# Input layer in three products of high and low parts, cache sums by additions of halves over two tiles

## The chip, the cores and the metric

The kernel runs on one core of a Trainium2 chip. What counts is the device time in microseconds of one execution, as the median of a few runs. A core has TensorE (in the profile PE, its weight loads PEld), VectorE (DVE), ScalarE (ACT), GpSimd (POOL) and SyncE (SP, a queue that only starts DMAs here). They run side by side and meet only at semaphores. A matmul writes PSUM; the other operands lie in SBUF.

## What is computed

One inference step of a decoder of two layers, for a prompt of 512 tokens and 8 samples of 4 tokens that share all weights. Only the beginning of layer 0 matters here:

```
h  = rmsnorm(x)                                # 544 tokens, 1024 channels
z  = h @ w_in                                  # 15 blocks of 128 columns: pooling u, queries q, six key/value parts, gates
u  -> trailing means over 2/4/8/16 positions, minus the token, a small linear map per group
compressed caches, for each of 8 samples:      # past of 4096 rows, keys and values
    sums over 16 rows -> means of 32 rows at stride 16 -> @ w_ck, @ w_cv
```

After that come compressed, selected and windowed attention, an output projection, cross-attention and a feed-forward part, and the second layer, which the change leaves as they are.

## The kernel before

All tensors are laid out with channels on the 128 partitions; `x`, `h` (8 chunks of 128 x 544) and `z` (`big`, 22 chunks) stay in SBUF. The 544 tokens are taken in two halves of 272 columns, since a PSUM accumulator `accp[q]` is two banks. There are four accumulators, used in turn; `FIRST` (lines 113 to 122) is the order in which the steps of the input stage take them: `in m` (one block of 128 output columns of the input layer), `mean b` (the means of sample b: eight matmuls whose results go to `meant`), `cmp b` (the linear map on them), `pool c`. Before, `mean b` follows `in 2b+1`, and `cmp b` follows `in 2b+2`.

Two ways of multiplying are in the kernel. `plain` (line 1687) multiplies in float32: 16 matmuls for one block, which the profile shows as 32 records. `chunk` (line 1698) takes both operands apart into a high part in the format fp32r and a rest, and adds three products: 48 matmuls for one block. For it ScalarE copies a block of weights into `whi` (`w_hi`, line 716; two buffers in turn, so that of block b waits until block b-2 is used) and VectorE subtracts it from the weights in place (`w_lo`, line 1206). The input layer uses `plain`; all the large layers behind it use `chunk`.

Weights come through a ring `wring` of four blocks of 512 KB that SyncE loads (line 516), each as soon as the block four before it is used. The past of the compressed caches comes through a ring `cring` of four tiles of 1 MB (128 partitions x 2048, 16 rows of 128 channels each on a partition): 32 tiles, four for each sample (keys in two tiles, then values in two). GpSimd starts them as indirect DMAs (`tile`, line 568, issued at line 581), each as soon as VectorE has used the tile before it in its place (`sub_ready`). The page numbers that these DMAs need are made by VectorE (line 1143) out of a constant. VectorE sums each tile over its 16 rows with one reduction (line 1257) into `subs`; `mean b` of TensorE waits for the sums of sample b.

Between the samples VectorE copies a chunk of `z` into `ext` (lines 1261 and 1262), GpSimd adds up the trailing windows over it (line 618: one, two, three and four additions for the four groups, each 128 x 665 to 679, and a small correction at line 624) and VectorE subtracts the token (lines 1268 and 1270, `pool_d`). In GpSimd's own order the windows of group 0 come after tile 3, of group 1 after tile 9, of group 2 after tile 15 and of group 3 after tile 21; the tiles behind them are issued only then. ScalarE empties each accumulator (`evict`, line 792). Before the tiles, VectorE works out a softplus for the second layer with a chain of small instructions (lines 1230 to 1246). The stage ends with the four `pool` steps and `cmp 7`, after which small preparations for the prompt's attention follow (lines 1276 to 1333).

## Time and profile before

| | |
|---|---|
| median of 3 runs | 1954.94 us (1949.24 to 1956.05) |
| the profiled execution | 1953.7 us, of it span 1951.9 us |
| PE busy | 1792.9 us, 92% of the span |
| DVE busy | 957.5 us, 49% |
| ACT busy | 695.0 us, 36% |
| POOL busy | 200.4 us, 10% |
| DMA | 254.73 MB, mean 131 GB/s |

How to read the rows below: times are in microseconds from the start of the span. A row of the timeline is the start, the duration, the engine, the line of the kernel, the operation, what is written and read, and how many instructions were merged; in brackets stands for how long the engine had been idle before it, and what released it. TensorE pipelines its matmuls, so its durations overlap slightly. A busy share is an average, so what bounds a stage has to be read in that stage.

### The profile page before, as it was taken

What the parts mean: (1) busy time and instruction counts of PE and PEld (TensorE: products, weight loads), DVE (VectorE), ACT (ScalarE), POOL (GpSimd) and SP (SyncE); (2) the same over time, 40 slices, a digit from 0 to 9 for tenths busy, and PEclk for the clock granted to TensorE, in tenths of its full rate; (3) what the DMA queues carried; (4) which work ended last, traced back from release to release, by engine and by line L of the source; (5) the groups of instructions that cost most, each with busy time, mean ns of one, the idle gap of its engine ahead of it and who ended that gap; (6) DMA issues with size and microseconds to landing.
All of it is one profiled execution on the core that took longest, in us unless ns stands there. A gap on an engine that the chain in (4) does not pass through costs nothing.

```text
span 1951.9 us, 31793 instructions
## 1 busy us (share of the span) xinstructions
PE 1792.9 (92%) x13495; PEld 1633.2 (84%) x13495; DVE 957.5 (49%) x1296; ACT 695.0 (36%) x1159; POOL 200.4 (10%) x198
## 2 busy tenths in 40 slices
PE   5997667789999989999999899799999899999996
PEld 3786444569896989999999898798969899999996
DVE  6895565453844264444422483838342644444223
ACT  2112454354624342222222316545243422222221
POOL 1431000322211100000000002022011000000000
PEclk9998799999999999999999899899999899999998
DMA  6898001873545212222222122245452122222221
GB/s 230 315 360 322 1 1 66 342 294 130 185 161 227 67 54 89 91 89 86 83 90 89 63 81 79 88 169 185 152 227 70 51 90 91 87 86 83 90 90 65
DMA packets 59654, 254.73 MB, mean 131 GB/s; under 512 B 10224, under 2 KB 10624, under 8 KB 45904
## 3 DMA queue, kind: packets, MB, share of 16 engines
q1 hardware_dynamic: 40320, 135.39, 21.6%
q0 software_dynamic: 14656, 109.53, 14.2%
q10 hardware_dynamic: 4576, 8.34, 1.2%
q8 instruction: 78, 1.28, 0.3%
q14 instruction: 24, 0.20, 0.0%
HBM read 244.89 MB, written 12.68 MB: 132 GB/s over the span
## 4 chain that ended last, share of the span: by engine, by line
PE 80%; DVE 11%; ACT 4%; DMA 3%; issue 2%; POOL 1%; SPq 0%; DVEq 0%; ACTq 0%; POOLq 0%
PE ps L1671 77%; PE ps L1988 2%; DVE big L1257 1%; DVE small L1343 1%; ACT work L863 1%; DVE work L1353 1%; DVE wring_r L1210 1%; ACT whi_r L723 1%; DMA work<-in_memv 1%; DVE work L1165 1%; ACT work L918 1%; DMA big<-in_slck,idx 1%; DVE x L1170 1%; DVE ps L1342 1%; DMA big<-in_mem 1%
## 5 line engine op out<-in xcount | busy, mean ns | idle before, releaser
L1671 PE MATMUL ps<-work_r,whi_r 128*128 128x272 f32 x4352 | 758.7, 291 | 31.5 <-ACT work_r L735 16.3
L1671 PEld LDWEIGHTS ps<-work_r,whi_r 128*128 128x128 f32 x4352 | 631.0, 190 | 43.8 <-issue 28.1
L723 ACT ACTIVATE whi_r<-wring 128x1024 fp32r<-128x1024 f32 (+1 forms) x232 | 242.5, 1045 | 784.8 <-PE ps L1671 783.6
L1671 PE MATMUL ps<-work_r,wring_r 128*128 128x272 f32 x2432 | 511.2, 291 | 0.0
L1210 DVE TENSOR_TENSOR wring_r<-wring,whi_r 128x1024 fp32r<-128x1024 f32 (+1 forms) x232 | 281.2, 1212 | 419.0 <-ACT whi_r L723 418.9
L1671 PEld LDWEIGHTS ps<-work_r,wring_r 128*128 128x128 f32 x2432 | 386.3, 191 | 0.0
L1671 PE MATMUL ps<-mc_r,whi_r 128*128 128x272 f32 x1216 | 246.4, 288 | 0.0
L598 POOL TENSOR_TENSOR sums<-sums 128x544 f32<-128x544 f32 (+1 forms) x60 | 83.6, 1394 | 1091.1 <-ACT sums L677 1089.7
L1671 PE MATMUL ps<-big_r,whi_r 128*128 128x272 f32 (+1 forms) x960 | 193.9, 287 | 0.0
L1671 PEld LDWEIGHTS ps<-mc_r,whi_r 128*128 128x128 f32 x1216 | 189.1, 188 | 0.2
L1671 PEld LDWEIGHTS ps<-big_r,whi_r 128*128 128x128 f32 x960 | 151.4, 189 | 0.6 <-DVE wring_r L1210 0.4
L1671 PE MATMUL ps<-mc_r,wring_r 128*128 128x272 f32 x704 | 147.7, 288 | 0.0
L1671 PE MATMUL ps<-work,wring 128*128 128x272 f32 x480 | 119.0, 409 | 6.7 <-DVE work L1160 6.7
L1257 DVE TENSOR_REDUCE big<-mc 128x128 f32<-128x2048 f32 x32 | 115.6, 3681 | 10.7 <-DMA mc<-in_cmpk,idx 7.8
L1671 PEld LDWEIGHTS ps<-work,wring 128*128 128x128 f32 x480 | 95.2, 200 | 27.8 <-issue 7.4
L1671 PEld LDWEIGHTS ps<-mc_r,wring_r 128*128 128x128 f32 x704 | 110.7, 189 | 0.0
L1550 DVE TENSOR_TENSOR kstore<-ps,rinv 128x544 f32<-128x544 f32 x44 | 31.9, 724 | 153.8 <-PE ps L1671 153.8
L1545 DVE TENSOR_TENSOR big<-ps,rinv 128x544 f32 (+1 forms) x44 | 31.9, 724 | 112.1 <-PE ps L1671 112.0
L1671 PE MATMUL ps<-sums,cst 128*128 128x272 f32 (+1 forms) x176 | 53.5, 437 | 19.1 <-DMA cst<-in_const 13.5
L1904 PEld LDWEIGHTS ps<-cst,work 128*128 128x128 f32 x160 | 18.5, 149 | 58.0 <-DVE work L1353 55.4
L1904 PE MATMUL ps<-cst,work 128*128 128x128 f32 x160 | 29.0, 313 | 37.7 <-DVE work L1353 37.7
L1671 PE MATMUL ps<-work,big 128*64 128x128 f32 (+3 forms) x552 | 60.5, 350 | 0.2 <-DMA mc<-in_memv 0.2
(309 smaller groups left out, 1896.7 us busy)
## 6 DMA issues: line engine op xcount, KB each, us to landing
wring<-w_ffn SPq DMA_DIRECT2D x88, 512.0 KB, 3.5
wring<-w_down SPq DMA_DIRECT2D x32, 512.0 KB, 3.5
mc<-in_memk POOLq DMA_DIRECT2D x12, 1024.0 KB, 9.3
wring<-w_w_out SPq DMA_DIRECT2D x16, 512.0 KB, 3.8
wring<-w_mk SPq DMA_DIRECT2D x16, 512.0 KB, 3.5
wring<-w_mv SPq DMA_DIRECT2D x16, 512.0 KB, 3.5
wring<-w_xq SPq DMA_DIRECT2D x16, 512.0 KB, 3.5
wring<-w_xo SPq DMA_DIRECT2D x16, 512.0 KB, 3.6
```

The lines of the kernel that those rows point to most:

```text
L598: pool.tensor_tensor(ssum[:, 0:wd], sq[:, 0, 0:wd] if c == 1 else ssum[:, 0:wd], sq[:, c % 2, 0:wd], ALU.add).then_inc(S("sq_summed"), 1)
L723: act.activation(dst, src, ACT.Copy).then_inc(S("w_hi"), 1)
L863: act.activation(pp[:, u % 2, g, 0:n], ps[:, 2 * (u % 2) + g, 0:n], ACT.Exp, bias=pst[:, u % 2, 1, g:g + 1], scale=SC, accum_out=pst[:, u ...
L918: act.activation(piece, piece, ACT.Exp, bias=sst[:, 3 * hb + 2, 1:2], scale=SC, accum_out=sxs[:, k:k + 1]).then_inc(S("sx_exp"), 1)
L1165: dve.tensor_tensor(y[:, c, :], y[:, c, :], rinv[:, :], ALU.mult).then_inc(S("y_scaled"), 1)
L1210: dve.tensor_tensor(lo, src, F(hi), ALU.subtract).then_inc(S("w_lo"), 1)
L1257: dve.tensor_reduce(subs[:, n % 8, :], src.rearrange("p (r c) -> p c r", r=SUB), AXX, ALU.add).then_inc(S("sub_ready"), 1)
L1545: dve.tensor_tensor(halves(hid[j]), accp[g % 4], halves(rinv[:, :]), ALU.mult).then_inc(drained[g % 4], 1)
L1550: dve.tensor_tensor(halves(uprow[:, j, :]), accp[g % 4], halves(rinv[:, :]), ALU.mult).then_inc(drained[g % 4], 1)
L1671: return pe.matmul(out, lhsT, rhs, start=start, stop=stop, **kw)
L1904: last = pe.transpose(ps[:, 4 + g, k * P:k * P + P], pp[:, u % 2, g, k * P:k * P + P], ident)
L1988: last = pe.transpose(ps[:, j, r * P:r * P + P], kt_[:, at:at + P], ident)
```

## The change

The input layer goes through three products of high and low parts, as the other layers do. The sum over 16 rows becomes four additions of halves, each over two tiles at once, in place in the ring. The order of `FIRST`, the place of the pooling buffer `ext` and the places of a few small loads and chains follow from that.

```diff
     for m in range(NIN):
         FIRST.append(("in", m))
-        if m % 2 == 1:
-            FIRST.append(("mean", m // 2))
-        elif m >= 2:
+        if m % 2 == 0 and m:
+            FIRST.append(("mean", m // 2 - 1))
+        elif m >= 3:
             FIRST.append(("cmp", m // 2 - 1))
+    FIRST.append(("cmp", 6))
     FIRST.append(("mean", 7))
-SPLIT = [b for name, (b0, k, _) in WSEG.items() if name not in ("w_in", "lru") for b in range(b0, b0 + k)]
+SPLIT = [b for name, (b0, k, _) in WSEG.items() if name != "lru" for b in range(b0, b0 + k)]
-        ext = swork[:, ybase:ybase + 4 * EXT].rearrange("p (g n) -> p g n", g=4)
+        ext = big[:, 10:15, :].rearrange("p c t -> p (c t)").rearrange("p (g n) -> p g n", g=4)
  # SyncE: poolw, wcmp and lruh are no longer loaded ahead of the weights, but ahead of block 3
+                    if b == 3:
+                        sp.dma_start(poolw_sb, a["poolw"]).then_inc(S("small_loaded"), 16)
+                        sp.dma_start(wcmp_sb, a["wcmp"]).then_inc(S("small_loaded"), 16)
+                        sp.dma_start(lh0[:, :, :], a["lruh"]).then_inc(S("small_loaded"), 16)
  # GpSimd
+            pool.dma_start(sub8[:, :], a["const"][:, at_ - 1:at_ + 1]).then_inc(S("pages_loaded"), 16)
+                elif s == NC + XC:
+                    acc_done(pool, ACC["in", NIN - 1])
             pool.wait_ge(S("idx_ready"), 1)
+            pool.wait_ge(S("x_loaded3"), 16)
  # ScalarE
             act.wait_ge(S("pool_set"), 1)
+            w_hi(0)
             root("mix0")
-            act.wait_ge(S("sp_abs"), 1)
-            act.activation(spb[:, 16:24], spb[:, 24:32], ACT.Exp, scale=-1.0).then_inc(S("sp_exp"), 1)
+            for c in range(8):
+                act.wait_ge(S("h_ready"), c + 1)
+                act.activation(yr[:, c, :], h[:, c, :], ACT.Copy).then_inc(S("h_hi"), 1)
+                if c == 3:
+                    w_hi(1)
                 if kind == "in":
+                    if k == 10:
+                        act.wait_ge(S("pool_d"), 4)
                     evict(g, halves(big[:, k, :]), accp[g % 4])
+                    if k + 2 < NIN:
+                        w_hi(k + 2)
  # VectorE: the page numbers first, the softplus chain after the preparations' memsets (line 1303)
+            dve.wait_ge(S("pages_loaded"), 32)
+            dve.tensor_scalar(idx[:, :], idx[:, :], 8.0, sub8[:, 1:2], ALU.mult, ALU.add).then_inc(S("idx_ready"), 1)
             sums("mix0", 1)
+            w_lo(0)
             norm_apply("mix0", 0)
+            for c in range(8):
+                dve.wait_ge(S("h_hi"), c + 1)
+                dve.tensor_tensor(hr[:, c, :], h[:, c, :], F(yr[:, c, :]), ALU.subtract).then_inc(S("h_lo"), 1)
+            w_lo(1)
             for b in range(NB):
                 for kv in range(2):
-                    for hh in range(2):
-                        n = 4 * b + 2 * kv + hh
-                        src = tile_in(dve, "cmp", b, "kv"[kv], hh)
-                        if b >= 2:
-                            acc_done(dve, ACC["mean", b - 2])
-                        dve.tensor_reduce(subs[:, n % 8, :], src.rearrange("p (r c) -> p c r", r=SUB), AXX,
-                                          ALU.add).then_inc(S("sub_ready"), 1)
+                    if 2 * b + kv + 2 < NIN:
+                        w_lo(2 * b + kv + 2)
+                    n = 4 * b + 2 * kv
+                    tile_in(dve, "cmp", b, "kv"[kv], 0)
+                    tile_in(dve, "cmp", b, "kv"[kv], 1)
+                    if b >= 2:
+                        acc_done(dve, ACC["mean", b - 2])
+                    two = cring[:, n % NC:n % NC + 2, :]
+                    for half in (1024, 512, 256):
+                        link(dve.tensor_tensor(two[:, :, 0:half], two[:, :, 0:half], two[:, :, half:2 * half], ALU.add))
+                    dve.tensor_tensor(subs[:, n % 8:n % 8 + 2, :], two[:, :, 0:P], two[:, :, P:2 * P],
+                                      ALU.add).then_inc(S("sub_ready"), 2)
  # TensorE
-                if kind == "in":
-                    last = plain(g, WSEG["w_in"][0] + k, h, 8, 0, KC, None if k else "h_ready")
+                if kind == "in" and k:
+                    last = chunk(g, k, yr, hr)
+                elif kind == "in":
+                    ...   # block 0: high parts of h as they arrive against wh and wl, then the low parts against wh
```

`link` waits until its own instruction has ended. `w_hi` and `w_lo` are the helpers that stand in the kernel already. The lines that begin with # only say whose code the lines under them are.

## Rows read from the trace of the kernel before

**Rows 1.** The page: busy time, share of the span and instructions of each engine.
```profile
PE 1792.9 (92%) x13495; PEld 1633.2 (84%) x13495; DVE 957.5 (49%) x1296; ACT 695.0 (36%) x1159; POOL 200.4 (10%) x198
```
**Rows 2.** Windows: stretch, length, engines busy (instructions), granted clock, DMA share, GB/s.
```profile
120.00:140.00 20.00, 20.00 (x92) 16.81 (x91) 19.28 (x6) 3.07 (x6) 5.62 (x6) 1.00 0.97 378
```
**Rows 3.** Timeline of TensorE from `in 7` on.
```profile
89.15 7.50 PE L1671 MATMUL ps<-work,wring 128*128 128x272 f32 x32
...
104.69 1.89 PE L1671 MATMUL ps<-cst,big 128*128 128x256 f32 x8
```
**Rows 4.** Windows, columns as in rows 2: TensorE after a pause, and in the feed-forward layer.
```profile
48.00:50.00 2.00, 2.00 (x6) 1.53 (x5) 0.00 (x0) 0.60 (x1) 1.78 (x3) 0.50 0.04 8
740.00:760.00 20.00, 20.00 (x162) 20.00 (x161) 8.39 (x10) 5.06 (x6) 0.00 (x0) 1.00 0.26 80
```
**Rows 5.** Groups by form: line, operation, shapes, count, busy us, mean ns, idle before.
```profile
L1210 DVE TENSOR_TENSOR wring_r<-wring,whi_r 128x1024 fp32r<-128x1024 f32 x216 | 265.9, 1231 | 347.8 <-ACT whi_r L723 347.6
L723 ACT ACTIVATE whi_r<-wring 128x1024 fp32r<-128x1024 f32 x216 | 228.9, 1060 | 723.6 <-PE ps L1671 722.4 <-ACT sums L677 0.7 <-ACT sums L701 0.5
L1257 DVE TENSOR_REDUCE big<-mc 128x128 f32<-128x2048 f32 x32 | 115.6, 3681 | 10.7 <-DMA mc<-in_cmpk,idx 7.8 <-DMA mc<-in_cmpv,idx 2.9
L1225 DVE TENSOR_TENSOR mc_r<-mc,work_r 128x544 fp32r<-128x544 f32 x32 | 22.2, 721 | 19.2 <-ACT work_r L748 19.2
L1342 DVE TENSOR_TENSOR ps<-ps,cst 128x256 f32<-128x256 f32 x32 | 13.6, 426 | 5.3 <-PE ps L1671 5.3
L795 ACT ACTIVATE big<-ps 128x544 f32<-128x544 f32 x15 | 9.4, 624 | 102.3 <-PE ps L1671 102.3
L1462 DVE TENSOR_TENSOR big_r<-big,big_r 128x2048 fp32r<-128x2048 f32 x2 | 4.9, 2460 | 1.8 <-ACT big_r L775 1.8
```
**Rows 6.** Timeline of the beginning, VectorE and TensorE.
```profile
19.64 3.55 DVE L1153 RECIPROCAL rinv<-sums 128x544 f32<-128x544 f32 x1 [5.92 <-ACT sums L689]
23.23 5.66 DVE L1160 SCALAR_TENSOR_TENSOR work<-x,par,rinv 128x544 f32<-128x544 f32 x8
...
32.66 14.27 DVE L1257 TENSOR_REDUCE big<-mc 128x128 f32<-128x2048 f32 x4
...
46.99 1.22 PE L1671 MATMUL ps<-cst,big 128*128 128x256 f32 x2 [2.80 <-DVE big L1257]
```
**Rows 7.** Line 516, issues from 5 to 15 us: the first four weight blocks.
```profile
DMA to landing us min/median/max: 8.4/9.5/12.2
```
**Rows 8.** Timeline: how sample 1 follows sample 0.
```profile
47.44 1.31 POOL L618 TENSOR_TENSOR mc<-work 128x679 f32<-128x679 f32 x1 [28.65 <-DVE work L1262]
48.00 10.00 PE L1671 MATMUL ps<-work,wring 128*128 128x272 f32 x32
...
49.19 0.97 POOL L581 DMA_INDIRECT mc<-in_cmpk,idx  x1
69.65 0.80 PE L1671 MATMUL ps<-cst,big 128*128 128x256 f32 x2 [2.15 <-DVE big L1257]
```
**Rows 9.** Line 581, issues from 48 to 54 us: tiles 4 to 7.
```profile
DMA to landing us min/median/max: 6.0/8.2/10.6
```
**Rows 10.** Timeline of the next stage: VectorE and GpSimd side by side.
```profile
532.11 1.88 DVE L1218 SCALAR_TENSOR_TENSOR work_r<-x,par,work_r 128x544 fp32r<-128x544 f32 x1
533.96 2.39 POOL L598 TENSOR_TENSOR sums<-sums 128x544 f32<-128x544 f32 x1 [0.55 <-ACT sums L677]
```
**Rows 11.** Line 1218, whole execution: least, median, greatest duration (ns).
```profile
L1218 DVE SCALAR_TENSOR_TENSOR work_r<-x,par,work_r x40: 771/774/1884, 518.0 to 1538.3; 128x544 fp32r<-128x544 f32 x40
```
**Rows 12.** Timeline: an indirect DMA is issued while VectorE subtracts.
```profile
118.45 0.69 DVE L1268 SCALAR_TENSOR_TENSOR mc<-mc,big 128x512 f32<-128x512 f32 x1
118.56 1.44 POOL L581 DMA_INDIRECT mc<-in_cmpv,idx  x1
```
**Rows 13.** Timeline of TensorE: `mean 7` begins.
```profile
166.44 1.89 PE L1671 MATMUL ps<-cst,big 128*128 128x256 f32 x8
```
**Rows 14.** Timeline of VectorE in the preparations.
```profile
188.05 0.18 DVE L1306 TENSOR_TENSOR big<-ps,cst 128x24 f32<-128x24 f32 x1 [11.34 <-PE ps L1671]
```

More of the change, by code:

```diff
@@ L321, in decoder_step @@
         idx = sb("idx", [P, 16], I32)
+        sub8 = sb("sub8", [P, 2])
         small = sb("small", [P, 640])
@@ L347, in decoder_step @@
         flat = big[:, 15:22, :].rearrange("p c t -> p (c t)")
+        poolw_sb = flat[:, 2560:3072].rearrange("p (g n) -> p g n", g=4)
+        wcmp_sb = flat[:, 3072:3328].rearrange("p (g n) -> p g n", g=2)
         meant = flat[:, 1024:1536].rearrange("p (k n) -> p k n", k=2)
@@ L547, in _ @@
             pool.dma_start(idx[:, :], a["pages"]).then_inc(S("pages_loaded"), 16)
+            at_ = CONST["subrow"][0]
+            pool.dma_start(sub8[:, :], a["const"][:, at_ - 1:at_ + 1]).then_inc(S("pages_loaded"), 16)
             pool.memset(epsc[:, :], EPS).then_inc(S("pool_set"), 1)
@@ L842, in _ @@
                                ACT.Copy).then_inc(S("prep_ready"), 1)
+            act.wait_ge(S("sp_abs"), 1)
+            act.activation(spb[:, 16:24], spb[:, 24:32], ACT.Exp, scale=-1.0).then_inc(S("sp_exp"), 1)
             act.wait_ge(S("prep_pe"), 5)
@@ L1303, in _ @@
             dve.memset(pce, 0.0).then_inc(S("prep_dve"), 1)
+            lam = par[:, PARAM["lam"]:PARAM["lam"] + 8]
+            link(dve.tensor_scalar(spb[:, 32:40], lam, -1.0, None, ALU.mult))
+            dve.tensor_tensor(spb[:, 24:32], lam, spb[:, 32:40], ALU.max).then_inc(S("sp_abs"), 1)
+            dve.wait_ge(S("sp_exp"), 1)
+            e, z, s1, s2, acc = spb[:, 16:24], spb[:, 32:40], spb[:, 40:48], spb[:, 48:56], spb[:, 56:64]
+            link(dve.tensor_scalar(s1, e, 2.0, None, ALU.add))
+            link(dve.reciprocal(s1, s1))
+            link(dve.tensor_tensor(s1, s1, e, ALU.mult))
+            link(dve.tensor_tensor(s2, s1, s1, ALU.mult))
+            link(dve.tensor_scalar(acc, s2, 1.0 / 17, None, ALU.mult))
+            for k in (15, 13, 11, 9, 7, 5, 3):
+                link(dve.scalar_tensor_tensor(out=acc, in0=acc, scalar=1.0 / k, in1=s2, op0=ALU.add, op1=ALU.mult))
+            link(dve.scalar_tensor_tensor(out=acc, in0=acc, scalar=1.0, in1=s1, op0=ALU.add, op1=ALU.mult))
+            link(dve.tensor_scalar(z, z, 0.0, None, ALU.max))
+            link(dve.scalar_tensor_tensor(out=acc, in0=acc, scalar=2.0, in1=z, op0=ALU.mult, op1=ALU.add))
+            dve.tensor_scalar(lsp, acc, 8.0, None, ALU.mult)
+            dve.tensor_scalar(lsn, acc, -8.0, None, ALU.mult).then_inc(S("sp_ready"), 1)
             for hb in range(2):
@@ L1820, in _ @@
                 acc_free(pe, g)
-                if kind == "in":
-                    last = plain(g, WSEG["w_in"][0] + k, h, 8, 0, KC, None if k else "h_ready")
+                if kind == "in" and k:
+                    last = chunk(g, k, yr, hr)
+                elif kind == "in":
+                    _, wl, wh = block_at(0, KB)
+                    pe.wait_ge(S("w_lo"), 1)
+                    for c in range(KC):
+                        pe.wait_ge(S("h_hi"), c + 1)
+                        for wt in (wh, wl):
+                            for a_ in range(2):
+                                mm(accp[g % 4][:, a_, :], wt[:, c * P:c * P + P], yr[:, c, a_ * H:a_ * H + H],
+                                   c == 0 and wt is wh, False, skip_group_check=True)
+                    for c in range(KC):
+                        pe.wait_ge(S("h_lo"), c + 1)
+                        for a_ in range(2):
+                            last = mm(accp[g % 4][:, a_, :], wh[:, c * P:c * P + P], hr[:, c, a_ * H:a_ * H + H],
+                                      False, c == KC - 1, skip_group_check=True)
                 elif kind == "mean":
```

24 lines of the change are left out of this document (removed).

## The prediction, made before the changed kernel had run

> **What bounds the kernel now.** I read the page first: TensorE is busy for 92% of the span [rows 1], so an average says that a shorter input layer helps. But only the input stage changes, so I read that stage. The window from 120 to 140 us, one of four alike from 80 to 160, shows three resources full at once: TensorE 20.0 of 20, VectorE 19.3 of 20, DMA share 0.97 at 378 GB/s [rows 2]. The chain of waits names TensorE, but with almost nothing to spare elsewhere. The timeline gives the period of one sample: `in 7` starts at 89.15 and `mean 3`, with 1.9 the last step of that period, ends at 106.6; less 0.15 of overlap 17.3 us, of which two blocks of `plain` are 2 x 7.5 and `mean` and `cmp` the other 2.3 [rows 3]. Ahead of that the stage waits for data: `mean 0` can end only at 46.99 and `mean 1` at 69.65 [rows 6, 8]. `mean 7` starts at 166.44 [rows 13]. I follow T(b), the moment when the sums of sample b are ready; before, T(0) = 47.0, T(1) = 69.7.
>
> **TensorE.** A matmul of `chunk` takes 20 / 162 = 0.1235 us [rows 4], a block 48 x 0.1235 = 5.9 us, against 7.5: 1.6 saved, 24 for 15 blocks. TensorE alone would now need 2 x 5.9 + 2.3 = 14.1 us for a sample.
>
> **VectorE.** Removed for a pair of tiles: 2 x 3.68 = 7.4 us [rows 5]. Added: additions of 2048, 1024, 512 and 256 elements. The rows give 2.3 to 2.46, 1.23 and 0.43 for the first, second and fourth, and 721 ns for 544 elements the third at 0.69; with 0.04 for each `link`, 4.7 us [rows 5]. The subtraction in `w_lo` adds 1.23 for each block, 2.5 for a sample. So a sample costs 2 x (4.7 + 1.23) = 11.9 instead of 14.7, and with 1.5 for the copies and subtractions of pooling 13.4. No bound by itself.
>
> **DMA.** A sample brings 4 tiles of 1.05 MB, two blocks of 0.52 and, from `in 8` on, two outputs of 0.28: 5.8 MB. At the full rate that the windows show, 378 / 0.97 = 390 GB/s [rows 2], that is 14.9 us. So even with TensorE at 14.1 the period can't fall much below 15.
>
> **New waits.** (1) `w_hi` of block 2b+3 may write its buffer only when block 2b+1 is used, and stands on ScalarE behind that block's `evict`; `w_lo` stands on VectorE ahead of the second pair of sample b, and everything of sample b is queued behind it. That closes a loop: end of the block, `evict` 0.2 + 0.62, `w_hi` 1.06, `w_lo` 1.23, pair 4.7, the pair's four products of `mean` 1.0, next odd block 5.9 [rows 4, 5]: 14.7, with the hand-overs between engines 15. (2) The ring is given back in pairs. After release GpSimd needs 0.3, an issue of 0.94 and 0.3 more before the second issue, whose tile lands some 8.2 us later [rows 8, 9], so a place comes round after 0.3 + 1.25 + 8.5 + 4.7 = 14.8 us at best.
>
> **The shared path of VectorE and GpSimd.** Reductions left GpSimd alone: its window additions last 1.31 [rows 8]. Additions of two tensors in SBUF don't. Where both engines run such work, VectorE's 0.77 becomes 1.88, and an addition of GpSimd takes 2.39 though the longer ones of rows 8 take 1.31 [rows 8, 10, 11]: each waits out the other's. VectorE now does such work nearly all the time, and ten window additions fall into it. Price: 0 if they fall into VectorE's waits, 1.3 each for VectorE and up to 2.3 each for GpSimd otherwise; I take 1.1, from rows 10 (1.88 - 0.77), for additions of groups 2 and 3. An indirect DMA issued while VectorE subtracted took 1.44 instead of 0.94 [rows 12]; for the issues I take 0.5, with 0 and 2.3 (the first addition) as ends.
> The Trainium skill (SBUF — State Buffer, Who interferes with whom) infers that such an addition doesn't hold up descriptor generation, since that needs the write side; the 1.44 of rows 12 speaks against it. By that rule the issues would cost nothing and the time would be about 2 us lower.
>
> **The sum, step by step.** Beginning: the first weight block lands 8.4 us after its issue at 7.45 at the earliest [rows 7]; `w_hi(0)` then stands ahead of `root`, which I price at 0 to 3.2 (latest of rows 7), taking 0.5 as three small loads are gone. The softplus chain leaves VectorE here (28.9 to 32.66, 3.8 us), and reappears where VectorE is idle 11.3 us [rows 14], so it costs nothing there; if that cover were gone, 4. In its place: `h` ready at 29.4 instead of 28.9 [rows 6], eight low parts 8 x 0.72 = 5.8 to 35.2, `w_lo(1)` to 36.4, `w_lo(2)` (after `in 0`, `evict`, `w_hi`) to 38.6, pair to 43.3, `w_lo(3)` (`in 1` ends 42.3, evict and `w_hi` to 44.3) to 45.5, pair: T(0) = 50.2, 3.2 later.
> T(1): 0.5 copy, 1.75 windows of group 0, second issue at +3.5, landed +11.7, pair, `w_lo`, pair: +22.3, so 72.5. The earlier page numbers bring nothing, since these tiles wait for group 0.
> T(2): tiles 10 and 11 wait for group 1. 1.5 for `ext` and `pool_d`, windows of 2.8 stretched to 5, second issue at +8, landed +16.3, pair: +21, 93.5. TensorE idles meanwhile. After such a pause its clock is granted at 0.50, 1.2 GHz, and a block of 7.5 takes 10.0 [rows 4, 8].
> T(3): loop 15 + 3 windows x 1.1 = 18.3: 111.8. T(4): 15 + 4 x 1.1 = 19.4: 131.2; GpSimd's four additions now come in the middle of the second pair. T(5): 15 + 2.5, since TensorE stands for over 4 us and the next block starts at half clock (10.0 - 7.5 [rows 8]): 148.7. The wait of `in 10` for `pool_d` 4, because `ext` lies in `big` 10 to 14, falls into slack: VectorE has 2 us more there without copies. T(6) and T(7): no more `w_lo`, so the ring, 14.8 each: 178.3.
> Before, `mean 7` ended at 168.2; now at 178.3 + 1.0 = 179.3, +11.1. `pool` and `cmp 7` (8 products of 4.7 us together) follow a pause of TensorE of over 8 us, at half clock at first: +2. In all +13. The wait of GpSimd for `in 14` ahead of a tile in `whi`, the later parity of the two `whi` buffers and the memory order behind the stage touch nothing that isn't idle for 100 us more. 1953.7 of the profiled execution + 13 = 1967 (the median of the runs shown is 1.2 above that execution).
>
> **The rivals.**
> A, the forecast: additions collide with GpSimd, ring and loop set 15 and more. 1967, chance 0.38.
> B, the collisions fall into waits that are there anyway: T(2) at 72.5 + 18.5, three periods of 15, two of 14.8: T(7) = 165.6, `mean 7` ends 1.6 earlier than before, the clock takes 2 back. 1954, chance 0.30. For it: rows 12 cost 0.5 only. Against: rows 10.
> C, TensorE sets the pace: pairs always there, 14.1 a sample from T(1) on, T(7) = 72.5 + 6 x 14.1 = 157, no slow clock: 9.4 to 10 less, 1944. It needs 5.8 MB in 14.1 us, 411 GB/s, more than rows 2 show at a share of 0.97. Chance 0.08.
> D, the other way, the issues suffer fully: each of the issues for a pair waits for an addition of 1.2 to 2.3 us, the place comes round after 17 and more; it decides as soon as issue and landing together exceed 11 us, the loop's slack. Four samples by 2.5: 1977, chance 0.20.
> E, the change doesn't do what it says: the additions over two places of the ring aren't faster than the reductions (as soon as they take over 6.2 us a pair, they and `w_lo` make 14.8). Then 1.5 more for each pair behind T(1): 1985, chance 0.04.
>
> **How the numbers follow.** The likeliest is A, 1967. 0.5% is 9.8 us, about what a measurement of this kernel can tell from no change: same reaches from 1945 to 1965. A lies above it in two thirds of its spread, D and E wholly: slower 0.52. B and the rest of A: same 0.40. C, mostly below: faster 0.08. The range reaches down into B and up to D: 1948 to 1979, which leaves out C, E and the ends of B and D. A's own range is 1958 to 1975.
>
> **What would show it.** The first rows to read are the last two records of each `mean`: 50, 72.5, 93.5, 112, 131, 149, 163, 178. A period below 15 speaks for C. The four additions of a pair in 4.7 us would show the price right; rows of 2.5 to 3.6 instead of 2.3 for the first, and GpSimd's window additions over 2 us, would show the collision; issues of line 581 over 1.4 us would show D. `w_lo` idle until `w_hi` shows the loop, additions idle until a DMA the ring. Granted clock below 1 after T(1) shows the pauses. Wrong would be the whole if the later stages moved by more than a microsecond or two, or if DMA reached over 400 GB/s throughout.

## The result, and the profile after

The changed kernel takes 1973.73 us (median; 1971.86 to 1977.25), the kernel before, run beside it, 1955.49 (1949.24 to 1957.74). The ratio is 1.0097, 95% interval 1.0078 to 1.0115: slower, by 18 us, a little under 1%. The profiled execution has a span of 1970.1 us against 1951.9, with the page's busy times of all engines (compare rows 1):

```profile
PE 1784.2 (91%) x13735; PEld 1639.9 (83%) x13735; DVE 947.3 (48%) x1351; ACT 713.8 (36%) x1182; POOL 215.1 (11%) x199
```

TensorE and VectorE are busy for less time than before, by 9 and 10 us, and the kernel is 18 us longer: the time went into waits. To find them I read two moments: T(b), when the additions of sample b's second pair end, and the end of the input stage, which is the first `memset` of the preparations behind it. In the timeline of VectorE of the kernel after that is this row:

```profile
190.89 0.48 DVE L1298 MEMSET big<- 128x512 f32 x1 [7.59 <-PE ps L1699]
```

In the kernel before the same `memset` starts at 173.06. So 17.8 of the 18.2 us stand inside this stage; from there to the end of the span it is 1778.8 us before and 1779.2 after.

| us | T(0) | T(1) | T(2) | T(3) | T(4) | T(5) | T(6) | T(7) | stage end |
|---|---|---|---|---|---|---|---|---|---|
| before | 46.9 | 69.6 | 87.4 | 102.9 | 118.4 | 134.6 | 148.9 | 163.3 | 173.1 |
| forecast for after | 50.2 | 72.5 | 93.5 | 111.8 | 131.2 | 148.7 | 163.5 | 178.3 | 186.2 |
| after | 48.9 | 74.7 | 98.2 | 114.8 | 134.9 | 151.9 | 167.6 | 182.5 | 190.9 |

(The forecast gave no stage end; 186.2 is 173.1 and its 13.1.) Two steps hold about half of the loss: T(0) to T(1) takes 25.8 instead of 22.7, T(1) to T(2) 23.4 instead of 17.8. The timeline of VectorE for them, where the additions of halves are lines 1267 and 1268 and `w_lo` is line 1228:

```profile
49.24 1.22 DVE L1228 TENSOR_TENSOR wring_r<-wring,whi_r 128x1024 fp32r<-128x1024 f32 x1
62.98 4.28 DVE L1267 TENSOR_TENSOR mc<-mc 128x2048 f32<-128x2048 f32 x3 [12.52 <-DMA mc<-in_cmpk,idx]
...
69.93 4.28 DVE L1267 TENSOR_TENSOR mc<-mc 128x2048 f32<-128x2048 f32 x3 [1.01 <-DMA mc<-in_cmpv,idx]
...
77.62 5.68 DVE L1267 TENSOR_TENSOR mc<-mc 128x2048 f32<-128x2048 f32 x3 [0.62 <-issue]
...
93.33 4.28 DVE L1267 TENSOR_TENSOR mc<-mc 128x2048 f32<-128x2048 f32 x3 [6.85 <-DMA mc<-in_cmpv,idx]
```

Ahead of the first pair of sample 1 VectorE is idle for 12.52 us, until the cache pages are there. What they wait for stands in the timeline of GpSimd (window additions are line 626, their correction line 632, issues of pages line 588):

```profile
49.41 2.22 POOL L626 TENSOR_TENSOR mc<-big 128x679 f32<-128x679 f32 x1 [32.97 <-DVE big L1273]
51.71 0.22 POOL L632 TENSOR_TENSOR mc<-mc,cst 128x16 f32<-128x16 f32 x1
52.07 0.97 POOL L588 DMA_INDIRECT mc<-in_cmpk,idx  x1
53.35 0.94 POOL L588 DMA_INDIRECT mc<-in_cmpk,idx  x1 [0.31 <-issue]
...
68.06 1.68 POOL L588 DMA_INDIRECT mc<-in_cmpk,idx  x1 [11.28 <-DVE big L1268]
70.04 3.00 POOL L588 DMA_INDIRECT mc<-in_cmpk,idx  x1 [0.30 <-issue]
76.01 2.17 POOL L626 TENSOR_TENSOR mc<-big 128x679 f32<-128x679 f32 x1 [2.98 <-DVE mc L1281]
78.25 3.24 POOL L626 TENSOR_TENSOR mc<-mc 128x677 f32<-128x677 f32 x1
81.58 1.08 POOL L632 TENSOR_TENSOR mc<-mc,cst 128x16 f32<-128x16 f32 x1
82.80 1.35 POOL L588 DMA_INDIRECT mc<-in_cmpv,idx  x1
```

In these rows a window addition that took 1.31 before takes 2.2 to 3.2 beside additions or subtractions of VectorE, and an issue that took 0.94 takes up to 3.00. But the windows themselves are the smaller part of the delay. Place 0 of the ring is free at 40.6, and its next page is issued at 52.07: until 49.41 GpSimd waits for `ext`, which VectorE writes only behind all the sums of sample 0, and only 2.7 us are the window and its correction. Last, the waits of this stage (13 to 190 us; who waited for whom, total, times, longest) and VectorE's groups by form, 0 to 200 us, columns as in rows 5:

```profile
PE ps L1699 <- DVE big L1268: 33.4, 8, 6.8
DVE mc L1267 <- DMA mc<-in_cmpk,idx: 15.3, 2, 12.5
DVE mc L1267 <- DMA mc<-in_cmpv,idx: 15.3, 5, 6.9
DVE wring_r L1228 <- ACT whi_r L731: 14.8, 9, 3.3
```
```profile
L1267 DVE TENSOR_TENSOR mc<-mc 128x2048 f32<-128x2048 f32 x16 | 38.2, 2385 | 32.3 <-DMA mc<-in_cmpk,idx 15.3 <-DMA mc<-in_cmpv,idx 15.3 <-issue 1.8
L1267 DVE TENSOR_TENSOR mc<-mc 128x1024 f32<-128x1024 f32 x16 | 22.6, 1412 | 0.6
L1267 DVE TENSOR_TENSOR mc<-mc 128x512 f32<-128x512 f32 x16 | 13.1, 816 | 0.5
L1268 DVE TENSOR_TENSOR big<-mc 128x256 f32<-128x256 f32 x16 | 8.9, 558 | 1.7
```

The additions are cheaper than the reductions were: 38.2 + 22.6 + 13.1 + 8.9 = 82.8 us against 115.6 in rows 5. But they wait 30.6 us for pages, where the reductions waited 10.7.

### The profile page after: what moved, and what is told of

It reads as the page before. It is cut to its first block, busy times and chain, and to the rows that moved or that the text cites. A ratio compares the mean times of both kernels' runs of the same rounds, so it can differ in the third digit from the quotient of the medians.

```text
span 1970.1 us, 32376 instructions
## 1 busy us (share of the span) xinstructions
PE 1784.2 (91%) x13735; PEld 1639.9 (83%) x13735; DVE 947.3 (48%) x1351; ACT 713.8 (36%) x1182; POOL 215.1 (11%) x199
## 3 DMA queue, kind: packets, MB, share of 16 engines
q0 software_dynamic: 14688, 109.53, 14.1%
q8 instruction: 80, 1.31, 0.3%
## 4 chain that ended last, share of the span: by engine, by line
PE 75%; DVE 12%; DMA 5%; ACT 4%; issue 3%; POOL 1%; SPq 0%; DVEq 0%; ACTq 0%; POOLq 0%
PE ps L1699 72%; DVE mc L1267 2%; DMA mc<-in_cmpv,idx 2%; PE ps L2030 2%; DMA work<-in_memv 1%; DVE small L1371 1%; ACT work L881 1%; DVE work L1381 1%; DVE wring_r L1228 1%; ACT whi_r L731 1%; DMA mc<-in_cmpk,idx 1%; DVE work L1183 1%; ACT work L936 1%; DMA big<-in_slck,idx 1%; DVE x L1188 1%
## 5 line engine op out<-in xcount | busy, mean ns | idle before, releaser
L1699 PE MATMUL ps<-work_r,whi_r 128*128 128x272 f32 x4832 | 846.4, 293 | 38.6 <-ACT work_r L743 16.3
L1699 PEld LDWEIGHTS ps<-work_r,whi_r 128*128 128x128 f32 x4832 | 704.1, 191 | 53.6 <-issue 34.7
L1699 PE MATMUL ps<-work_r,wring_r 128*128 128x272 f32 x2672 | 562.7, 291 | 0.0
L731 ACT ACTIVATE whi_r<-wring 128x1024 fp32r<-128x1024 f32 (+1 forms) x247 | 258.1, 1046 | 788.8 <-PE ps L1699 785.4
L1228 DVE TENSOR_TENSOR wring_r<-wring,whi_r 128x1024 fp32r<-128x1024 f32 (+1 forms) x247 | 299.6, 1213 | 434.3 <-ACT whi_r L731 434.0
L1699 PEld LDWEIGHTS ps<-work_r,wring_r 128*128 128x128 f32 x2672 | 425.8, 192 | 0.0
L1267 DVE TENSOR_TENSOR mc<-mc 128x2048 f32<-128x2048 f32 (+2 forms) x48 | 73.8, 1538 | 33.4 <-DMA mc<-in_cmpk,idx 15.3
L1699 PE MATMUL ps<-sums,cst 128*128 128x272 f32 (+1 forms) x176 | 52.9, 433 | 20.2 <-DMA cst<-in_const 13.4
L803 ACT ACTIVATE big<-ps 128x544 f32<-128x544 f32 (+1 forms) x23 | 14.1, 615 | 124.9 <-PE ps L1699 113.2
L1699 PEld LDWEIGHTS ps<-sums,cst 128*128 128x128 f32 x176 | 34.2, 210 | 27.2 <-DMA cst<-in_const 13.4
L1699 PE MATMUL ps<-work,big 128*64 128x128 f32 (+2 forms) x512 | 54.2, 357 | 0.2 <-DMA mc<-in_memv 0.2
```

The costliest lines, as they stand in the source:

```text
L731: act.activation(dst, src, ACT.Copy).then_inc(S("w_hi"), 1)
L1228: dve.tensor_tensor(lo, src, F(hi), ALU.subtract).then_inc(S("w_lo"), 1)
L1267: link(dve.tensor_tensor(two[:, :, 0:half], two[:, :, 0:half], two[:, :, half:2 * half], ALU.add))
L1699: return pe.matmul(out, lhsT, rhs, start=start, stop=stop, **kw)
```

## The experiments

Theory at the start: the faster products of TensorE and the faster sums of VectorE don't show, because pages reach VectorE late (GpSimd's windows stand ahead of the issues, and additions and windows stretch each other), and because the ring is given back in pairs. First rival: TensorE's new products, with their low parts made on VectorE, cost the time, whatever form the sums have. Second rival: the additions cost it.

The end to end times of one kernel in one session scatter by up to 12 us, and the profiled executions differ by up to 9 us behind this stage (1776.8 to 1786.0 us), where nothing was edited. So I give both the ratio to the kernel before, over all runs, and the end of the stage in the profiled execution, and build on what the second says. It is one execution each, and kernels with the same program up to there end the first pair of additions between 40.5 (e7) and 42.6 us (e6); so a difference of up to 2 us between two stage ends tells nothing by itself.

| kernel | ratio (95% interval) | T(1) | T(7) | stage end | against before |
|---|---|---|---|---|---|
| before | 1 | 69.6 | 163.3 | 173.1 | |
| after | 1.0097 (1.0078 to 1.0115) | 74.7 | 182.5 | 190.9 | +17.8 |
| e1 products alone | 1.0079 (1.0050 to 1.0108) | 76.6 | 182.8 | 189.8 | +16.7 |
| e2 additions alone | 1.0032 (1.0014 to 1.0050) | 64.8 | 168.6 | 175.1 | +2.1 |
| e3 windows only write | 1.0047 (1.0030 to 1.0065) | 74.6 | 177.2 | 185.4 | +12.4 |
| e4 after, tiles ahead | 1.0010 (0.9995 to 1.0026) | 62.7 | 162.8 | 170.4 | -2.6 |
| e5 before, tiles ahead | 0.9975 (0.9957 to 0.9993) | 62.4 | 152.6 | 169.1 | -4.0 |
| e6 = e4, `w_lo` late | 1.0024 (1.0008 to 1.0039) | 66.6 | 169.6 | 177.0 | +3.9 |
| e7 = e4, windows on VectorE | 0.9980 (0.9967 to 0.9993) | 63.6 | 163.5 | 171.2 | -1.9 |
| e8 = after, single tiles | 1.0042 (1.0025 to 1.0059) | 73.1 | 175.5 | 183.2 | +10.1 |
| e9 = e4, single tiles | 0.9948 (0.9934 to 0.9962) | 64.1 | 158.3 | 165.6 | -7.5 |
| e10 = e9, windows on VectorE | 0.9953 (0.9940 to 0.9965) | 65.5 | 158.0 | 164.9 | -8.2 |
| e11 = e1, tiles ahead | 1.0069 (1.0048 to 1.0089) | 71.6 | 176.2 | 184.0 | +10.9 |
| e12 = e2, tiles ahead | 0.9986 (0.9973 to 0.9999) | 60.7 | 161.4 | 168.9 | -4.1 |

### e1: the products alone

The kernel after with the sums as before. "Products" stands here, and in the table below, for everything in the change but the additions: the order of `FIRST`, the place of `ext` and the moved chains and loads are in it too, and no run separates them.

```diff
-                    two = cring[:, n % NC:n % NC + 2, :]
-                    for half in (1024, 512, 256):
...
+                    for hh in range(2):
+                        src = tile_in(dve, "cmp", b, "kv"[kv], hh)
...
+                        dve.tensor_reduce(subs[:, (n + hh) % 8, :], src.rearrange("p (r c) -> p c r", r=SUB), AXX,
```

> The changed kernel, but with one reduction for each tile again, so that tiles are given back one by one and VectorE reads one tensor from SBUF. Theory (the additions, given back in pairs and colliding with GpSimd, cost the time): the reductions cost VectorE 14.7 us a sample, with two w_lo 17.2 and with the copies of pooling 18.7, so VectorE becomes the bound instead; sums of sample 7 ready near 178 to 181 us, total 1968 to 1972. Rival (the three products are the only cause, through the loop from a block over w_hi and w_lo to the next mean, and the additions cost nothing): the loop is then 17.2 us and longer than now, total 1980 or more. Second rival (the additions and what follows from them are the whole cause, the products only gain): total at or below the kernel before, 1940 to 1956.

Measured: 1972.79 us, stage end 189.76. The theory came nearest (sums of sample 7 at 182.8 and a time 0.8 us over its range): VectorE is busy for 19.8 of the 20 us from 100 to 120 and for all of the 40 from 140 to 180. Both rivals fell. Practically the whole loss is there without a single addition of halves. Two of its rows, VectorE's and GpSimd's timeline:

```profile
52.50 1.22 DVE L1228 TENSOR_TENSOR wring_r<-wring,whi_r 128x1024 fp32r<-128x1024 f32 x1
```
```profile
52.67 2.22 POOL L626 TENSOR_TENSOR mc<-big 128x679 f32<-128x679 f32 x1 [34.39 <-DVE big L1270]
```

The stretched window addition is there too: the subtraction of `w_lo`, at its side for 1.05 us, is enough. And sample 0 is ready only at 52.2, since the low parts and four reductions of 3.7 us now share VectorE.

### e2: the additions alone

The kernel before with the additions over pairs (the same lines the other way).

> The kernel before, with nothing changed but the sums: four additions of halves over two tiles. Theory: TensorE still needs 17.3 us a sample, the ring of pairs 14.8 and VectorE 11, so collisions and the ring hide behind TensorE; sums of sample 1 come some 5 us earlier, sample 2 about 2, after that TensorE sets the pace; total 1950 to 1956. Rival (the additions alone cost the time, by collisions with GpSimd and by giving back pairs): 1965 or more.

Measured: 1961.96 us, ratio 1.0032; stage end 175.11. The time is neither theory's. The first two samples came as the theory said (T(1) 4.8 us earlier, T(2) 2.2), but behind them TensorE doesn't set the pace: VectorE waits 36.7 us for pages in this stage, where the reductions waited 10.7. T(0) is 42.5, 4.4 us earlier than with reductions, and the stage ends 2.1 later: faster sums lose 6.5 us on the way. Where, for example, the timelines of VectorE and GpSimd show:

```profile
113.69 7.62 DVE L1259 TENSOR_TENSOR mc<-mc 128x2048 f32<-128x2048 f32 x3 [2.30 <-DMA mc<-in_cmpv,idx]
121.41 1.62 DVE L1260 TENSOR_TENSOR big<-mc 128x256 f32<-128x256 f32 x1
```
```profile
113.86 1.32 POOL L618 TENSOR_TENSOR mc<-work 128x679 f32<-128x679 f32 x1
115.26 7.49 POOL L618 TENSOR_TENSOR mc<-mc 128x677 f32<-128x677 f32 x3
```

A pair that takes 4.28 + 0.42 undisturbed takes 7.62 + 1.62 beside the windows of group 3, and three window additions take 7.49 where they took 4.38. The ratio says 6 us where the stage says 2; what the other four are stays open.

### e3: GpSimd's windows only write

The kernel after; each window addition becomes a `memset` of 1480 columns, about as long (1.33). The pooling branch is left out by this.

```diff
-                    pool.tensor_tensor(dst[:, lo:EXT], src[:, lo:EXT], src[:, lo - sh:EXT - sh],
-                                       ALU.add).then_inc(S("win_step"), 1)
+                    wide = mix[:, 0:4, :].rearrange("p c t -> p (c t)")[:, 288 * (lev % 2):288 * (lev % 2) + 1480]
+                    pool.memset(wide, 0.0).then_inc(S("win_step"), 1)
```

> The changed kernel with GpSimd's ten window additions replaced by memsets of 1480 columns, about as long (1.3 us) but with nothing read from SBUF; the pooling branch of the output is left out by this. Theory (VectorE's additions and GpSimd's additions wait out each other): the window steps shrink to 1.3 us each, the first addition of a pair to 2.3, sums of sample 2 come 3 us earlier, of sample 4 some 8 us in all; total 8 to 11 us less than the changed kernel, 1963 to 1966. Rival (the waits fall into time that is lost anyway to the DMA ring): within 3 us of the changed kernel, 1971 to 1974.

Measured: 1967.15 us, ratio 1.0047; stage end 185.42, 5.5 us less than after. By the ratio (1.0047 against 1.0097) it is about 10 us, as the theory said; by the stage it lies between theory and rival. GpSimd's timeline:

```profile
50.42 1.33 POOL L627 MEMSET mc<- 128x1480 f32 x1 [31.64 <-DVE big L1273]
...
70.17 2.72 POOL L588 DMA_INDIRECT mc<-in_cmpk,idx  x1 [0.30 <-issue]
75.84 2.72 POOL L627 MEMSET mc<- 128x1480 f32 x2 [2.94 <-DVE mc L1281]
```

The writes don't collide (1.33 and 2.72 for two, all ten 1.34 on average), and the four additions of all pairs take 74.1 us together instead of 82.8. So 5.5 of the 17.8 us, by the stage, are the collisions of window additions. The issue at 70.17 is stretched as before: that part is no matter of the windows.

### e4: tiles 4 to 7 ahead of the windows

The kernel after; GpSimd issues the pages of sample 1 as places come free, ahead of the windows of group 0, and four tiles instead of six between later groups.

```diff
-            for n in range(NC):
+            for n in range(2 * NC):
                 tile(n)
...
-            at = NC
+            at = 2 * NC
...
-                for _ in range(6):
+                for _ in range(4):
                     tile(at)
```

> The changed kernel with GpSimd's order changed: tiles 4 to 7 are issued ahead of the windows of group 0, and four tiles instead of six between the groups, so that each pair is issued as soon as its place is free. Theory (the time is lost where GpSimd's windows stand ahead of the issues, 12.5 us before sample 1 and 6.9 in sample 2): sums of sample 1 near 64 instead of 74.7, of sample 2 near 80 instead of 98, of sample 7 near 161 instead of 182.5; total 1951 to 1956. Rival (DMA bandwidth sets the pace and the waits only move): 5 us or less gained, 1968 and more.

Measured: 1955.54 us, ratio 1.0010, as the theory expected; stage end 170.44, 20.5 us less than after. VectorE's timeline:

```profile
51.14 4.78 DVE L1267 TENSOR_TENSOR mc<-mc 128x2048 f32<-128x2048 f32 x3 [1.64 <-DMA mc<-in_cmpk,idx]
```

The idle time of 12.52 us ahead of sample 1 is 1.64. T(1) is 12.0 us earlier than in the kernel after, T(2) 19.1, and T(7) 19.7: the two steps that wait for GpSimd were the whole difference, and nothing behind them made it up. The run changes the place of tiles 4 to 7 and that of the later groups' windows together; what each of the two is worth wasn't separated.

### e5: the same order in the kernel before

> The kernel before, with one edit: GpSimd issues the transfers of tiles 4 to 7 ahead of the window additions of group 0, and keeps four tiles instead of six between later groups. Theory (the order of GpSimd's work delays the pages of sample 1 in both kernels): the sums of sample 1 are ready at about 64 instead of 69.65 us, and since these steps are not made up for later, the time falls by about 5 us, to 1948 to 1952. Rival (the order matters only with the new inputs, because the old DVE reductions leave GpSimd alone, and the transfers' own rate sets sample 1): within 2 us of before, 1953 to 1957, with the sums of sample 1 later than 68 us.

Measured: 1952.98 us, ratio 0.9975, stage end 169.07, T(1) 62.4: the theory held. The sums came a little earlier than it said, the fall by the ratio is 4.9 us, and the time is 1 us above its range. The sums of the last sample are ready at 152.6, 10.7 us earlier than before, and the stage ends 4.0 earlier. Windows, columns as in rows 2, and VectorE's timeline, show what ends it now:

```profile
120.00:140.00 20.00, 20.00 (x92) 16.77 (x91) 20.00 (x7) 3.02 (x6) 6.11 (x7) 1.00 0.99 390
140.00:160.00 20.00, 20.00 (x92) 16.77 (x91) 12.63 (x4) 2.50 (x5) 6.47 (x9) 1.00 1.01 392
```
```profile
162.61 0.89 DVE L1283 COPY small<-big 64x32 f32<-64x32 f32 x8 [9.98 <-ACT big L795]
169.07 0.48 DVE L1287 MEMSET big<- 128x512 f32 x1 [5.58 <-PE ps L1671]
```

TensorE is full to the end of these windows, and VectorE waits for its products. So with the new order the old products are what ends last, and only 4.0 of the 10.7 us show.

### e6: `w_lo` behind the second pair

e4, with the subtraction for block 2b+3 moved behind the second pair of sample b:

```diff
-                    if 2 * b + kv + 2 < NIN:
-                        w_lo(2 * b + kv + 2)
+                    if not kv and 2 * b + 2 < NIN:
+                        w_lo(2 * b + 2)
...
+                    if kv and 2 * b + 3 < NIN:
+                        w_lo(2 * b + 3)
```

> The kernel with tiles 4 to 7 issued ahead, and besides it the subtraction that makes the low part of block 2b+3 of the weights moved behind the second pair of sample b. Theory (in the later samples a loop of TensorE's block, the copy to the high part, the subtraction and the pair sets the step, so the pair should not stand behind the subtraction): up to 1 us less for each sample, 1950 to 1953 where the kernel with tiles ahead took 1955.5. Rival (the steps are set by the landing of the pages and VectorE only waits less in one place and more in another): no change, 1954 to 1957.

Measured: 1961.69 us, stage end 176.97, 6.5 us more than e4. Both expectations fell. The loss comes in two steps. T(1) is 3.9 us later than in e4, since the pages of its second pair are used only 11.8 us after the second of their issues; why is open. T(5) is another 4.2 us later. VectorE's and GpSimd's timelines for that (T(4) is at 118.30):

```profile
113.51 4.27 DVE L1267 TENSOR_TENSOR mc<-mc 128x2048 f32<-128x2048 f32 x3
...
121.78 1.23 DVE L1228 TENSOR_TENSOR wring_r<-wring,whi_r 128x1024 fp32r<-128x1024 f32 x1 [1.64 <-ACT whi_r L731]
126.95 4.28 DVE L1267 TENSOR_TENSOR mc<-mc 128x2048 f32<-128x2048 f32 x3 [3.94 <-DMA mc<-in_cmpk,idx]
```
```profile
113.86 2.78 POOL L588 DMA_INDIRECT mc<-in_cmpk,idx  x1 [1.45 <-DVE big L1268]
116.94 0.94 POOL L588 DMA_INDIRECT mc<-in_cmpk,idx  x1 [0.30 <-issue]
```

With no subtraction between the two pairs, the issue for the places just freed begins 0.35 us behind a first addition and takes 2.78; in e4 the two issues of this place take 1.72 and 1.86. The pages are then used 10.0 us after the second issue, and that is the 3.94 us of waiting. The wait of 1.64 is no news of this run: e4 has it at 117.57 and the kernel after at 137.44. It is the wait of `in 10` for `pool_d` 4, handed on by ScalarE's `evict` and `w_hi`. So this edit moved the issues as well as the subtraction, and says nothing about the loop of the forecast, nor whether a subtraction ahead of the pair costs anything.

### e7: the windows on VectorE

e4; the window additions and corrections are written on VectorE behind the copies to `ext`, and taken out of GpSimd's list.

```diff
+                    src, lo = ext[:, b, :], 0
+                    for lev in range(b + 1):
+                        dst, sh = bufs[lev % 2], 1 << lev
+                        lo += sh
+                        link(dve.tensor_tensor(dst[:, lo:EXT], src[:, lo:EXT], src[:, lo - sh:EXT - sh], ALU.add))
+                        src = dst
```

> The kernel with tiles 4 to 7 issued ahead, and besides it the window additions and their corrections done by VectorE, so that GpSimd only issues transfers. By rows of the runs the windows are worth 5 to 6.5 us of collisions, and cost VectorE some 9 us of its own, part of it in its waits. Theory (the collisions are what is left of the loss): 1949 to 1953. Rival (VectorE's own 9 us stand on the path as the collisions did): 1955 to 1960.

Measured: 1952.89 us, inside the theory's range by the time, but the stage ends at 171.16, 0.7 later than e4. The row of three windows on VectorE:

```profile
79.53 0.87 DVE L1255 TENSOR_TENSOR mc<-big 128x679 f32<-128x679 f32 x1
80.43 1.76 DVE L1255 TENSOR_TENSOR mc<-mc 128x677 f32<-128x677 f32 x2
```

The four additions of all pairs take 74.1 us instead of 78.5 in e4 (those of 2048 elements 2288 ns on average instead of 2359), so the collisions are gone, and VectorE's own 0.87 for each window, 9.4 us with the corrections, takes their place. By the stage it is a draw; the ratio of 0.998 against 1.001 isn't explained by it.

### e8: each tile by itself

The kernel after, without pairs:

```diff
-                    two = cring[:, n % NC:n % NC + 2, :]
...
+                    for hh in range(2):
+                        one = tile_in(dve, "cmp", b, "kv"[kv], hh)
...
+                            link(dve.tensor_tensor(one[:, 0:half], one[:, 0:half], one[:, half:2 * half], ALU.add))
```

> The kernel after, with the additions of halves made for each tile by itself and not over a pair. Each tile is given back as soon as it is summed, and its sums start with the first of two landings. Theory (holding two buffers for a pair delays the next transfers): 3 to 5 us less than the kernel after, 1969 to 1971. Rival (the longer chain of smaller additions, some 0.8 us more for two tiles, is paid once a sample, and the collisions stay): 1973 to 1979.

Measured: 1965.45 us, stage end 183.20, 7.7 us less than after: more than the theory expected. A tile takes 2.41 + 0.29 = 2.7 us, two 5.4 instead of 4.7, and it pays still: the first tile's sum starts at its own landing, and its place is given back at once. Which of the two pays wasn't separated. Its last two steps take 13.4 and 13.9 us; with pairs they take 15.7 and 14.9.

### e9 and e10: both edits, and the windows on VectorE with them

> The kernel after with both orders changed: GpSimd issues tiles 4 to 7 ahead of the window additions, and the additions of halves are made for each tile by itself. Alone, the first took 20.5 us off the end of this stage (190.89 to 170.44) and the second 7.7 (to 183.20). Theory (with the pages early, what is left is the ring that waits for pairs: the waits for pages stand at 7 and 5 us in the kernel with tiles ahead): the sums of the last sample at about 156 instead of 162.8 us, the end of the stage at 164 to 167, the time 1948 to 1952. Rival (both edits cure the same wait, so the second brings nothing once the first is there): stage end 169 to 171, time 1953 to 1956.

> The same with the window additions and corrections done by VectorE as well. Alone on top of tiles ahead this moved the end of the stage from 170.44 to 171.16, that is by nothing. Theory (VectorE's own 9 us and the collisions cancel): within 2 us of the kernel with tiles ahead and single tiles. Rival (single tiles need VectorE free, so the windows on VectorE cost their own time): 3 to 6 us more than that kernel.

Measured: e9 1949.27 us, ratio 0.9948, stage end 165.60; e10 1948.14 us, 0.9953, 164.91. The theories of both held (only the last sums of e9 came at 158.3, not at about 156): the second edit brings 4.8 us on top of the first, and moving the windows brings nothing that can be told apart. Both are faster than the two kernels of this case. In e9 VectorE has hardly a wait left in the middle of the stage, and waits 4.4 us for pages in all (windows, columns as in rows 2):

```profile
60.00:80.00 20.00, 19.08 (x139) 17.96 (x138) 19.41 (x28) 5.85 (x9) 12.58 (x8) 1.00 0.94 331
80.00:100.00 20.00, 17.67 (x128) 16.66 (x129) 19.58 (x29) 4.88 (x8) 14.41 (x10) 1.00 0.86 327
```

### e11 and e12: each half of the change in the new order

e1 and e2 with the edit of e4.

> The kernel before with the products of high and low parts and with GpSimd's tiles 4 to 7 ahead, but one VectorE reduction for each tile, as before. End of this stage so far: before 173.06, additions alone 175.11, products alone 189.76, both 190.89; with tiles ahead: before 169.07, both 170.44. Theory (with reductions VectorE is the bound: 4 of 3.65, 2 low parts of 1.22, the copies and the means' inputs make some 18 us a sample, from the sums of sample 0 at 56 us on): the stage ends at 184 to 188, the time is 1966 to 1971; so the additions are worth some 15 us once the pages are early. Rival (late pages were all that made the products dear): the stage ends at 170 to 175, the time is 1952 to 1957.

> The kernel before with the additions over pairs and with GpSimd's tiles 4 to 7 ahead, but the products of the input layer as before. Theory (with the old products TensorE is what ends last once the pages are early: before with tiles ahead had its sums ready at 152.6 and still ended the stage at 169.07): the stage ends at 168 to 171, as without the additions, the time is 1951 to 1955. Rival (the additions free VectorE and this shows once the pages are early): the stage ends at 160 to 165, the time is 1943 to 1949.

Measured: e11 1966.22 us, stage end 183.97; e12 1952.34 us, stage end 168.94. Both theories held (e11 at the edge of its range). In e11 VectorE is the bound:

```profile
80.00:100.00 20.00, 17.97 (x135) 17.31 (x135) 19.79 (x12) 6.41 (x11) 9.83 (x8) 1.00 0.85 294
100.00:120.00 20.00, 16.95 (x114) 15.99 (x113) 19.83 (x12) 4.29 (x7) 13.20 (x10) 0.91 0.79 275
```

With them the stage ends of all eight combinations make a table:

| stage end, us | pages behind the windows (old) | tiles 4 to 7 ahead |
|---|---|---|
| neither | 173.1 | 169.1 |
| additions over pairs | 175.1 | 168.9 |
| products of high and low parts | 189.8 | 184.0 |
| both | 190.9 | 170.4 |

Read down the left column: the products cost 16.7, and the additions on top of them cost 1.1. On the right the products cost 14.9, and the additions on top of them gain 13.5. The 1.1 is too small to be told from nothing; 16.7, 14.9 and 13.5 aren't. The ratios, which rest on all runs, say the same: the additions on top of the products turn 1.0079 into 1.0097 on the left, where the intervals overlap, and 1.0069 into 1.0010 on the right. The additions pay for the products' load on VectorE only where the pages are early enough for VectorE to use the time it saves. And even there the whole change gains nothing over the kernel before in the same order: 170.4 against 169.1, and 1.0010 against 0.9975. Only with single tiles (e9: 165.6, 0.9948) do products and additions together get below it, by 3.5 us of stage end.

## Why the prediction was right or wrong

The direction was right and the time inside the range, 6.7 us above the forecast; 13 us of loss were forecast and 18 measured. Point by point:

**What bounds.** Right: only the input stage changed, and the stages behind it moved by 0.4 us in the profiled executions.

**T(0).** 50.2 forecast, 48.9 measured. `h` was ready at 27.2 instead of 29.4, and its eight low parts took 5.2 instead of 5.8. Against that, `w_lo(3)` waited 2.4 us for ScalarE's copy, where 1.0 was forecast. The softplus chain costs nothing that shows; the wait for `pool_d` 4 holds VectorE for 1.64 us in sample 5, and the step T(4) to T(5) was nevertheless shorter than forecast.

**T(0) to T(1), 22.3 forecast, 25.8 measured.** The chain was right, three terms were too small. The second issue starts 4.4 after T(0), not 3.5, because the one window addition takes 2.22 beside `w_lo` and was priced at the 1.31 of rows 8. Its pages are used 9.6 later, not 8.2: the median of rows 9 was taken, where a pair waits for the later of two landings, so the term should have leaned to their maximum of 10.6. And the second pair waited 1.0 for its own.

**T(1) to T(2), 21 forecast, 23.4 measured.** The second issue starts 9.7 after T(1), not 8: windows and correction end 6.65 after they begin, where 5 were forecast. The landing took 8.9. The stretch is the mechanism of the forecast, larger than it was set: 2.17 and 3.24 for the two window additions, 1.08 for a correction of 16 columns that took 0.22.

**T(2) to T(7).** 84.8 forecast, 84.3 measured, with single steps off by up to 1.6. The slow clock of T(5) was there: TensorE stood 5.17 us until T(4), the granted clock was 0.51 from 134 to 140 us, and the step took 17.0 where 17.5 were forecast. The price of 1.1 for a colliding addition was about right in sum: the additions took 82.8 us where 16 pairs without collisions take 74.1 (e3, e7), 8.7 more; the forecast had charged seven times 1.1 and the stretch in T(2). For GpSimd it was too low: ten window additions took 22.7 us instead of 13.4.

**The issues.** Forecast 0.5, ends 0 and 2.3. Measured 0.94 to 3.00, the longest 2.06 above the undisturbed: the one issue that begins during a first addition pays close to the upper end, and e4 shows it again (2.99, begun 0.1 after an addition). All 32 issues of the stage together took 37.3 us instead of 32.2. The Trainium skill (SBUF — State Buffer, Who interferes with whom) infers that such additions don't hold up descriptor generation; the issues of indirect DMAs differ from that, by up to 2.06 us here, and the prediction was right not to sum by it. The issues of plain DMAs agree with it: 0.53 and 0.52 beside an addition (last section). How much of the loss the issues are was not isolated: in e3 they are stretched as well.

**The later rows.** Loop and ring were forecast at 15 and 14.8. The last two steps took 15.7 and 14.9, and the ring part is shown by e8, where single tiles make them 13.4 and 13.9. The loop was argued; no run shows it: e6, meant to break it, moved the issues too.

**The tail.** 7.9 forecast, 8.4 measured.

**Rivals.** B (collisions hidden) fell: e3 finds 5.5 us of them on the path. C (TensorE paces at 14.1) fell by the steps, none of them below 14.9. E (additions not faster) fell by the groups by form. D (issues held up) is right about single issues, but not about every pair, and the sum came out between A and D.

**Sums and readings of the prediction.** The windows from 80 to 160 us of the kernel before aren't alike in DMA: they show 370, 331, 378 and 407 GB/s, the last at a share of 1.06. So 390 GB/s isn't a full rate, and the 411 that C needs was no strong reason against it; the changed kernel shows 407 from 160 to 180 us. In (2) the text has 8.2 for a landing and the sum 8.5; with 8.2 it is 14.4. No row gives the 2.3 of the first addition (it came out at 2.29 without collisions), and with three `link`s the terms make 4.8, which is what a pair takes. The two rows 10 touch each other for only 0.03 us: the 1.88 stood beside earlier additions of GpSimd, the 2.39 beside later work of VectorE. And by its own shares, slower is 0.49 and same 0.43, not 0.52 and 0.40.

**What the prediction missed.** It charged the loss behind T(0) mostly to the additions: their collisions and the ring of pairs. The table of stage ends says something else: in this order of work the additions cost 1.1 us on top of the products, which is within the scatter, and the products alone 16.7. The failing step is the part on VectorE, which set 11.9 against 14.7 us for a sample and never asked what 14.7 + 2.5 would do, so that the saving of the sums and the cost of the low parts disappeared in one sum. And it wrote of the pages that they "wait for group 0", took that order as given, and left it there. Changing it is worth 20.5 us in the changed kernel (e4) and 4.0 in the kernel before (e5).

## What to carry to other kernels

Follow the first item through the pipeline, and ask of each transfer that waits whether it has to: here an issue of pages stood behind additions that nobody needed yet, and behind the wait of those additions for their input, and the 19 us by which this held up the sums of sample 2 stayed to the end. When a change lightens one engine in one part and loads it in another, price the halves apart as well as together. Try to give buffers back one by one, even if the work on them is a little dearer that way; here it paid in both orders.

## What the runs showed of the hardware that I had not expected

- A two-input operation of VectorE and one of GpSimd, both on SBUF in fp32, can delay each other even when they overlap only briefly: 1.31 us became 2.22 beside one subtraction of 1.22 (after, e1), and a correction of 16 columns took 2.16 instead of 0.22 (e4: the row at 51.86, beside an addition of 2048). Not each is stretched that overlaps: in the kernel after, a window addition at 125.72 kept its 1.33, and the three additions of VectorE beside it and its followers took 7.40 instead of 4.28. `memset` of GpSimd in the same place was not stretched (e3: 1.33, and 2.72 for two).

```profile
51.86 2.16 POOL L632 TENSOR_TENSOR mc<-mc,cst 128x16 f32<-128x16 f32 x1
```

- An indirect DMA's issue on GpSimd, 0.94 us alone, takes 2.99 when an addition of VectorE begins 0.1 us ahead of it (e4, GpSimd and VectorE):

```profile
58.01 2.99 POOL L588 DMA_INDIRECT mc<-in_cmpk,idx  x1 [0.30 <-issue]
```
```profile
57.91 4.27 DVE L1267 TENSOR_TENSOR mc<-mc 128x2048 f32<-128x2048 f32 x3
```

- Beside VectorE's reductions of one input an issue kept its 0.94 (e5, GpSimd and VectorE):

```profile
40.85 0.94 POOL L581 DMA_INDIRECT mc<-in_cmpk,idx  x1 [2.64 <-DVE big L1257]
```
```profile
36.93 7.20 DVE L1257 TENSOR_REDUCE big<-mc 128x128 f32<-128x2048 f32 x2
```

- Plain DMAs that GpSimd issues beside such an addition aren't stretched: 0.53 and 0.52 (after), against 0.54 and 0.53 beside reductions (before); e4 has 0.54 and 0.53. The indirect ones read page numbers, `idx`, from SBUF and bring their pages there; these plain ones go from an input of the kernel straight to an output. Which of the two makes an issue wait was not tested.

```profile
170.63 0.53 POOL L641 DMA_DIRECT2D out_winv_s<-in_winold_v  x1
171.14 0.52 POOL L642 DMA_DIRECT2D out_poolold<-in_poolold  x1
```
```profile
170.38 4.28 DVE L1267 TENSOR_TENSOR mc<-mc 128x2048 f32<-128x2048 f32 x3 [2.78 <-DMA mc<-in_cmpk,idx]
```
